# Cached key and value pages on 64 partitions, two tokens each, in a hybrid decoder layer

## What was changed

A page is now loaded to 64 partitions, two consecutive tokens (4,096 bytes) on each; the other 64 partitions of the buffer take a second page. So the key at partition p, slot q, of a page is token 2p + q. Transposes read the page at its new place. The suffix bias is brought to the same order: VectorE writes even and odd tokens apart, and the store writes pieces of 64 keys where it wrote 128. The number of DMAs, the bytes and the matmuls stay as they are.

```diff
+        d_dealt = at("d_suffix_dealt", [P, 2, H_FX, HP], F32, T0)
...
         def suffix_vector(dve):
             dve.wait_ge(lf_scan, H_FX + 2)
-            nc.vector.tensor_tensor(d_inc[:, :, :], d_tot[:, :].rearrange("p (h o) -> p h o", o=1)
-                                    .to_broadcast([P, H_FX, PAGE]), d_inc[:, :, :], ALU.subtract).then_inc(suf_ready, 1)
+            for q in range(2):
+                nc.vector.tensor_tensor(d_dealt[:, q, :, :], d_tot[:, :].rearrange("p (h o) -> p h o", o=1)
+                                        .to_broadcast([P, H_FX, HP]), d_inc[:, :, q:PAGE:2], ALU.subtract).then_inc(suf_ready, 1)
 
         def suffix_store(sp):
-            sp.wait_ge(suf_ready, 1)
+            sp.wait_ge(suf_ready, 2)
             for r in range(8):
-                page, quad = 2 * (r // 4) + r % 2, r % 4 // 2
+                page, rows = r // 2, slice(r % 2 * HP, (r % 2 + 1) * HP)
                 for t in range(DS_):
-                    sp.dma_start(suf_d[:, quad, t, :, page, :], d_inc[r:P:8, :, :]).then_inc(suf_stored, 16)
+                    sp.dma_start(suf_d[:, :, t, :, page, rows], d_dealt[r:P:8, :, :, :]).then_inc(suf_stored, 16)
...
         def page_load(sp, page, cache, dst, landed):
-            sp.dma_start(dst, cache[0, ds(page, 1)].rearrange("o s h d -> (o s) (h d)")).then_inc(landed, 16)
+            sp.dma_start(dst, cache[0, ds(page, 1)].rearrange("o (r q) h d -> (o r) q (h d)", q=2)).then_inc(landed, 16)
+
+        def place_slot(m):
+            return 2 * (m % 2) + m // 2
...
             for m in range(SET_PAGES):
-                page_load(sp, pages[b][s * SET_PAGES + m], io["cache_k"], d_k[n % K_RING][:, m, :], dk_landed[n % K_RING])
+                page_load(sp, pages[b][s * SET_PAGES + m], io["cache_k"],
+                          d_k[n % K_RING][m % 2 * HP:(m % 2 + 1) * HP, m // 2 * 2:m // 2 * 2 + 2, :], dk_landed[n % K_RING])
...
-            for q in range(2):
-                page_load(sp, pages[b][8 * half + 4 * (k // 2) + 2 * q + k % 2], io["cache_v"], dst[:, q, :], landed)
+            for a in range(2):
+                page_load(sp, pages[b][8 * half + 2 * k + a], io["cache_v"], dst[a * HP:(a + 1) * HP, :, :], landed)
...
-                                          d_k[n % K_RING][rows, m, j * P:(j + 1) * P], ident[rows, rows])
+                                          d_k[n % K_RING][rows, place_slot(m), j * P:(j + 1) * P], ident[rows, rows])
```

## The program it belongs to

```python
def fox_decode(q, k, v, logf, k_past, v_past, logf_past):
    ...
    suffix = (lax.cumsum(lfp, axis=1, reverse=True) - lfp).transpose(0, 2, 1)
    cq = jnp.cumsum(logf, axis=1).transpose(0, 2, 1)
    s_past = jnp.einsum('bqhd,bkhd->bhqk', qf, k_past.astype(f32)) + cq[..., None] + suffix[:, :, None, :]
    ...
    p = jax.nn.softmax(jnp.concatenate([s_past, s_new], axis=-1), axis=-1)
    o = jnp.einsum('bhqk,bkhd->bqhd', p[..., :p_len], v_past.astype(f32))
    return o + jnp.einsum('bhqk,bkhd->bqhd', p[..., p_len:], v.astype(f32))
```

## Baseline

| what | value |
|---|---|
| median of 3 runs | 1224.69 us (1223.07 to 1227.74) |
| span of the profiled execution | 1220.4 us |
| TensorE busy | 1197.9 us (98%) |
| VectorE busy | 882.0 us (72%) |
| ScalarE busy | 582.0 us (48%) |
| GpSimd busy | 102.5 us (8%) |
| DMA packets | 195,634, 177.39 MB; 157,874 packets in the class "under 2 KB" and above 512 B |

### Its profile

One profiled execution on the slowest core, in us unless ns is written; L12 is line 12 of the kernel. 1 busy time (PEld: TensorE's weight loads), 2 busy tenths in 40 slices (PEclk: granted clock), 3 DMA queues, 4 the chain that ended last, 5 costly groups with the idle time before them and its releaser, 6 DMA issues.

```text
span 1220.4 us, 30115 instructions
## 1 busy us (share of the span) xinstructions
PE 1197.9 (98%) x12037; PEld 1118.1 (92%) x12037; DVE 882.0 (72%) x1660; ACT 582.0 (48%) x1086; POOL 102.5 (8%) x248
## 2 busy tenths in 40 slices
PE   9999999999999999999999999999999999999998
PEld 8999999999999999997666666599999999999998
DVE  6889848847959899746675676645789748838944
ACT  6354424524534344527776766634254425414534
POOL 1000000000013000001312522123000000000000
PEclk9999999999999999999999999999999999999999
DMA  8133333223334454366999997623133333233322
GB/s 213 52 87 104 113 95 101 87 90 104 96 98 156 127 134 104 105 242 205 326 347 371 360 363 249 227 89 86 53 99 102 103 95 105 87 107 83 96 79 74
DMA packets 195634, 177.39 MB, mean 145 GB/s; under 512 B 11921, under 2 KB 157874, under 8 KB 195250
## 3 DMA queue, kind: packets, MB, share of 16 engines
q1 hardware_dynamic: 194338, 171.93, 44.8%
q0 software_dynamic: 1104, 3.67, 0.9%
q10 hardware_dynamic: 64, 0.02, 0.0%
HBM read 164.42 MB, written 11.16 MB: 144 GB/s over the span
## 4 chain that ended last, share of the span: by engine, by line
PE 87%; DVE 5%; issue 3%; ACT 2%; SPq 2%; DMA 1%; POOL 0%; ACTq 0%; DVEq 0%
PE ps L2405 37%; PE ps L2267 33%; PE ps L1076 3%; PE ps L1161 2%; PE ps L2497 2%; SPq L672 2%; PE ps L1176 1%; PE ps L834 1%; PE ps L1001 1%; PE ps L1021 1%; PE ps L1041 1%; PE ps L2513 0%; DMA w_raw<-in_w_in_mix 0%; DMA gain_rows<-in_norm_final 0%; PE ps L982 0%
## 5 line engine op out<-in xcount | busy, mean ns | idle before, releaser
L2405 PE MATMUL ps<-b_lo,z_hi 128*128 128x272 f32 x1232 | 357.8, 290 | 0.0
L2405 PE MATMUL ps<-b_hi,z_lo 128*128 128x272 f32 x1008 | 290.6, 288 | 0.0
L2405 PE MATMUL ps<-b_hi,z_hi 128*128 128x272 f32 x1008 | 290.2, 288 | 0.0
L2405 PEld LDWEIGHTS ps<-b_lo,z_hi 128*128 128x128 f32 x1232 | 231.2, 188 | 0.0
L2405 PEld LDWEIGHTS ps<-b_hi,z_hi 128*128 128x128 f32 x1008 | 190.1, 189 | 0.0
L2405 PEld LDWEIGHTS ps<-b_hi,z_lo 128*128 128x128 f32 x1008 | 189.8, 188 | 0.0
L2562 ACT ACTIVATE w_hi<-w_raw 128x1536 fp32r<-128x1536 f32 (+2 forms) x48 | 74.7, 1556 | 161.8 <-PE ps L2267 161.8
L2267 PE MATMUL ps<-g_hi,w_hi 128*128 128x272 f32 x704 | 148.0, 289 | 0.3 <-DVE g_lo L2906 0.3
L2267 PE MATMUL ps<-g_lo,w_hi 128*128 128x272 f32 x704 | 147.6, 288 | 0.0
L2267 PE MATMUL ps<-g_hi,w_lo 128*128 128x272 f32 x704 | 146.7, 287 | 0.0
L3038 DVE SCALAR_TENSOR_TENSOR xT<-ps,xT 128x544 f32<-128x544 f32 x70 | 47.4, 718 | 97.9 <-PE ps L2267 97.9
(11 more groups left out here) (443 smaller groups left out, 2437.9 us busy)
## 6 DMA issues: line engine op xcount, KB each, us to landing
w_raw<-in_ffn_w_in SPq DMA_DIRECT2D x87, 512.0 KB, 5.0
d_keys<-in_cache_k SPq DMA_DIRECT2D x128, 256.0 KB, 5.6
d_values<-in_cache_v SPq DMA_DIRECT2D x124, 256.0 KB, 6.4
w_raw<-in_ffn_w_out SPq DMA_DIRECT2D x48, 384.0 KB, 3.6
w_raw<-in_w_in_mix SPq DMA_DIRECT2D x28, 512.0 KB, 4.8
w_raw<-in_ffn_w_out SPq DMA_DIRECT2D x16, 256.0 KB, 2.9
w_raw<-in_w_out_mix SPq DMA_DIRECT2D x8, 512.0 KB, 5.8
x_scratch<-xT SPq DMA_DIRECT2D x1, 2176.0 KB, 7.8
```

Of the source, the lines that this page charges most:

```text
L2405: mm = pe.matmul(bank(out), w[j][:, a, k * P:(k + 1) * P], x, start=(k == 0 and n_pass == 0 and not more), stop=(k == KB - 1 and n_pass == ...
```

## On the chip

Change in run time: +3.8%.

The changed kernel takes 1274.31 us (median of 6 runs, 1258.12 to 1286.87) where the kernel before takes 1222.87 us (median of 6, 1221.07 to 1227.74). The ratio is 1.0379, with a 95% interval of 1.0353 to 1.0404: slower by 3.8%, and outside the range forecast. The ratio leaves out two of the six runs of the changed kernel, 1284.21 and 1286.87 us, which count as slow; the medians hold them.

The account below looks back on a forecast made before the run. The prediction took TensorE to bound the mixing stage. From 1224.7 us it added 3.2 for the suffix store and split VectorE subtraction and took off 2 for freed DMA time: about 1226 us, range 1216 to 1237.

Parts of the forecast that it names:

- The step that failed: Mixing stage: TensorE almost never waits for pages, so cheaper transfers mostly free unneeded DMA time; at most 2 us gained.
- a gain of 2 us from freed DMA time: Mixing stage: short "issue" gaps on TensorE, if instructions arrive late behind page traffic, would shrink, giving back 2 us.
- The suffix store: Before the mixing stage: longer store issues and a split VectorE subtraction delay a weight load, stopping TensorE; 3.2 us added.
- A fourth dimension: Suffix store on SyncE's queue: the destination's extra dimension adds 0.1 us to each of 32 DMAs, 3 us.
- The rival with 1.0 us each: Suffix store: 256-byte writes take twice the DMA time and back up the queue; adds 13 us, 1238 us; no separate chance.
- The reading that the number of pieces hardly sets the issue time: Suffix store: doubling pieces hardly lengthens an issue, since a weight load with 1,024 pieces takes 0.37 to 0.60 us.

Follow-up runs that it names:

- the run made for it: Against the kernel with pages on every second partition, page-load patterns written with two dimensions instead of three where possible; 1236.08 us, ratio 1.0117.

## Review

### Why the prediction was wrong

It forecast no change, 1226 us (1216 to 1237), and gave a loss of over 0.5% a chance of 0.28. Measured were 1274.31 us, against 1222.87 before.

**The main cause.** A page that goes to 64 neighbouring partitions is moved more slowly, and the mixing stage has no DMA time to spare. In the stretch of the key transposes the DMA rate fell from 324 GB/s at a share of 0.92 to 263 GB/s at 1.02, and the same 67 MB and 3,875 matmuls took 257.1 us in place of 207.0. Moving the page to every second partition, with packets, counts and bytes kept, gave 1236.9 us, which returns 37 of the 51 us (34.5 of 49.8 by the profiled executions); keeping the 64 neighbouring partitions and going back to pieces of 2,048 bytes gave 1277.3 us, which returns nothing. The Trainium skill, page "SBUF — State Buffer", section "Door 1: The DMA port swizzle", says that partitions 0 to 63 reach 8 of the 16 ports through which DMA writes, and 64 to 127 the other 8. By that rule every second partition reaches all 16, and the two runs agree with it: with every second partition the 20 us windows reach 372 GB/s, with neighbouring ones, in the changed kernel, at most 302. Its asymptote for 8 ports, 218 GB/s, is below the 247 to 263 measured over the stage, where pages alternate between the two halves; no run here put all pages on one half. The cause of the 14 us that stay lost with every second partition is not isolated.

**The step that failed.** "So a cheaper transfer of the same bytes mostly frees DMA time that nobody waits for." It took the new transfer to be cheaper without giving a reason or a row for it, and gave the 64 partitions no price. The runs showed it dearer: 263 GB/s at a full DMA share where 324 GB/s had left a little room (0.92). It should have turned its rows round. With DMA shares of 93 to 104% from 600 to 680 us nobody waits for a page yet, but a slower transfer has no room. At 263 GB/s the 67 MB of the stretch need 67.1 / 0.263 = 255 us. That rate is taken over the stretch itself, so the sum is no proof of its own; what it adds is that at a share of 1.02 no DMA time is left over, and the bytes at that rate set the length. The strongest way to the slower side was looked for at the suffix store, and the larger risk stood in the windows already quoted.

**How the rate became time.** Of the 50.1 us, 28.3 are idle time of TensorE and 21.8 are matmuls that ran longer. The first are mostly stops marked "issue", in which TensorE waits for no semaphore (32.6 us in the stage where they were 6.5; 3.2 us with pages on every second partition, at a DMA share of 0.85). They come at the same instructions in two kernels with the same program for TensorE, in the midst of transposes with no wait between them, and 123 to 126 matmuls or a multiple of that apart. That is in keeping with blocks of instructions late behind page traffic; no record shows a block on its way. The prediction named this link, but as a gain of 2 us from freed DMA time; the sign was wrong. The second are the clock: behind a stop of 2.59 us a pair of matmuls took 1.07 us, and 0.60 us again a few us later. The mean granted clock over the stretch was 0.92, which is about 41 us at the lower level and accounts for about 20 of the 21.8 us. Some stops, though not all, stand ahead of such a fall. The prediction had no term for the clock, which was 1.00 in every window before.

**The suffix store.** It was to add 3.2 us through the weight load behind it. With the new store alone the kernel took 1222.78 us against 1223.05 (ratio 1.0002, 0.9992 to 1.0011). A fourth dimension and twice the pieces left an issue at 0.609 us, 0.600 before, where 0.1 us more was estimated. The rival with 1.0 us each, 1238 us, did not come either. The reading that the number of pieces hardly sets the issue time was right.

**What was not foreseen besides.** An issue of a page load to 64 partitions takes SyncE's queue 0.47 us where one to 128 takes 0.33. In the changed kernel the DMA engines are full, and no run separates the part of the queue there. In the kernel with every second partition, where the DMA engines have time to spare, 14 us stay lost, and the queue holds 18% of the chain of waits; that the queue causes them is argued from the chain and was not isolated, because the run made for it left the issue time as it was.

### What to carry to other kernels

Look at which partitions a load writes before looking at the size of its pieces: here the kernel with 64 neighbouring partitions was 51 to 54 us slower whatever the piece, and with the same 64 rows spread over all 128 partitions a page landed sooner than in the kernel before (4.5 us against 5.6) and all but 14 us of the loss were gone. Where the DMA share of a stage is near 1.0 and the bound engine is just not waiting, price the change as a rate: the stage's megabytes over the new GB/s, beside the stage's length. A stage that falls behind its DMA can pay twice, as this one did: 28.3 us of idle time, and 21.8 us of longer matmuls at a lower granted clock.

### What the runs showed of the hardware

- A mixture is no average: with only the value pages on 64 neighbouring partitions the rate was 259 GB/s from 560 to 740 us, as with all pages so (258), where 340 was the rate before; key pages on 128 partitions then landed after 11.5 us in place of 5.6, and the kernel took 1279.7 us. Why is open.
- The issue time on SyncE's queue does not follow the number of pieces: 0.333 us for a key page as 128 x 2,048 bytes (0.381 for a value page of the same shape), 0.469 for 64 x 4,096 on neighbouring and 0.475 on every second partition, 0.599 for 64 x 2 x 2,048; 0.600 and 0.609 us for the suffix store with 128 and 256 pieces.
- At a full DMA share TensorE stops at fixed instructions with no semaphore wait: 14 stops of 0.94 to 2.93 us in the mixing stage of the changed kernel, ten of them 1.9 us or longer, 123 to 126 matmuls or a multiple of that apart. The kernel before has three of over 0.9 us (1.50, 1.22, 1.16), the longest behind the same transpose as one of the 14.
